# Latent keys of a hybrid diffusion step: an unrolled tile loop, three buffers, and ScalarE copying raw keys and queries out of PSUM two tiles ahead

## The chip, the cores and the metric

The kernel runs on one core of a Trainium2 chip. The metric is the device time of one execution in microseconds, and the median of several executions is compared. All data are float32. The core has TensorE (PE in the rows, its weight loads apart as PEld), VectorE (DVE), ScalarE (ACT), GpSimd (POOL) and SyncE (SP). Each runs its own queue of instructions in order, and they wait for each other by semaphores. TensorE writes only to PSUM.

## What is computed

The reference is a two-layer network over 128 context tokens and 2048 latent tokens. Each layer projects the tokens, runs a recurrent mixer, a neighbourhood attention and a latent attention, and projects back. The part touched here makes the keys, values and queries of the latent attention from a compressed form:

```
def mla_q(cq, l, P, rope):
    q = heads(rms_norm(cq, P['mla_cq_norm'][l]) @ P['mla_w_uq'][l], N_MLA)
    q = rms_norm(q, P['mla_q_norm'][l])
    if rope:
        q = jnp.concatenate([q[..., :MLA_NOPE], axial_rope(q[..., MLA_NOPE:])], -1)
    return q

def mla_kv(ckv_n, krope, l, P, rope):
    B, T, _ = ckv_n.shape
    k_nope = heads(ckv_n @ P['mla_w_uk'][l], N_MLA)
    k_r = jnp.broadcast_to(krope[:, :, None, :], (B, T, N_MLA, MLA_ROPE))
    k = rms_norm(jnp.concatenate([k_nope, k_r], -1), P['mla_k_norm'][l])
    if rope:
        k = jnp.concatenate([k[..., :MLA_NOPE], axial_rope(k[..., MLA_NOPE:])], -1)
    v = heads(ckv_n @ P['mla_w_uv'][l], N_MLA)
    return k, v
```

There are 6 heads. A key or query has 64 unrotated elements and 32 rotated ones (96 together), and each head's 96 are normalised by the root of their mean square and then multiplied by a weight vector. The rotated key part is the same for all heads before the division.

## The kernel before

`build` runs the phases one after the other, with a barrier of all engines behind each: the modulation once, and for each of the two layers the projection, the scans, the neighbourhood attention, the latent keys (`phase_latent_keys`, the one that is changed), the context attention, the latent attention and the output. The program is laid out once for a layer and a loop over `l` executes it twice. The latent keys' phase therefore occurs twice in the trace, from about 2000 us and from about 5190 us.

The phase handles 19 tiles of 128 tokens (`NKT`): two tiles of cached context, one of the prompt, 16 of the latent tokens. `over_key_tiles` hands each engine's body the tile and the one before it: 5 tiles are written out, and 14 go through a hardware loop of two tiles a turn. Buffers that DMAs fill or TensorE reads exist twice (`t.p`, the parity of the tile), while `sq`, `sums` and all PSUM tensors exist once. For one tile the engines do this:

- SyncE waits until the tile two before is normalised (`norm_done`) and then issues four loads: the compressed keys `ckvT`, the rotary key `krope`, the cosines and sines `rope`, and the compressed queries `cqT` (L1891 to L1898).
- TensorE (`products`) multiplies them by `w_uk`, `w_uv` and `w_uq` into `ps_k`, `ps_v` and `ps_q` (L2023 to L2027). It waits for `tile_in` (the loads), for `used` (VectorE has read `ps_k` and `ps_q` of the tile before) and for `v_done`. Then `turns` transposes the tile before, head by head, into `ps_kT` and `ps_qT` (L2038).
- ScalarE (`squares`) squares `ps_k`, `ps_q` and `krope` into `sq` and copies `ps_v` to the value store (L1931 to L1934), takes the square root of the sums (L1938), and then (`move`) copies the transposed keys and queries of the tile before out of PSUM (L1944, L1948).
- VectorE (`norms`) sums the squares for each head (L1971 to L1974), rotates the shared key part (L1976, L1963 to L1966), takes the reciprocal of the root (L1983), and then scales keys and queries straight out of PSUM (L1992, L1996), multiplies both by the norm weights (L1999, L2000) and rotates the queries' rotary part (L1963 to L1966 again, now on `qr`). A drain (an instruction that waits until VectorE's pipeline is empty) stands between dependent steps, and the last one raises `norm_done` (L2005).
- GpSimd stores the transposed queries to HBM (L1911).

`hold` adds one semaphore increment of the engine's own behind each wait; the order of all work is the order of the code.

Of the kernel before, what the change touches and what calls it, by code (L numbers as in the profile page):

```python
# [1822 lines left out]
def phase_latent_keys(core, l, keys):  # L1823


    nc, d, hold = core.nc, core.dram, core.hold
    H = N_MLA
    QW = H * MLA_D
    HALF = ROPE // 2
    with ExitStack() as mem:  # L1830
        def sb(name, shape):
# [7 lines left out]
        ckvT = sb("k_ckvT", [P, 2, P])  # L1839
        cqT = sb("k_cqT", [P, 2, 2, P])  # L1840
        krope = sb("k_krope", [P, 2, ROPE])
        rope = sb("k_rope", [P, 2, ROPE])
        sq = sb("k_sq", [P, D_MLA + QW])
        sums = sb("k_sums", [P, 3, 13])
        k_tok = sb("k_k_tok", [P, 2, H, MLA_D])
        q_tok = sb("k_q_tok", [P, 2, H, MLA_D])
        krope_sq = sb("k_krope_sq", [P, ROPE])
# [9 lines left out]
        const_in, ready = core.sem("k_const_in"), core.sem("k_ready")  # L1857
        tile_in = [core.sem(f"k_tile{p}_in") for p in range(2)]
        qT_out = [core.sem(f"k_qT{p}_out") for p in range(2)]
        product, sq_done, sum_done, root_done, v_done, norm_done, turn_done, moved = (  # L1860
            core.sem(f"k_{n}") for n in ("product", "sq_done", "sum_done", "root_done", "v_done", "norm_done", "turn_done", "moved"))
        used = core.sem("k_used")


        each = 4 * 16

        def in_before(t):
            return t.h * each

        def q_before(t):  # L1870

            return (t.h - 1) * 16

        with nc.Block() as block:
            @block.sync
            def _(sp):
                sp.dma_start(ident[:, :], d["ident"]).then_inc(const_in, 16)
                for name, to in (("w_uk", w_uk), ("w_uv", w_uv)):
                    sp.dma_start(to[:, :], d[name][bass.ds(l, 1), :, :].rearrange("a p n -> (a p) n")).then_inc(const_in, 16)
                sp.dma_start(w_uq[:, :, :], d["w_uq"][bass.ds(l, 1), :, :].rearrange("a (k p) n -> p (a k) n", p=P)).then_inc(const_in, 16)  # L1880
                for i, name in enumerate(("q_norm", "k_norm")):
                    sp.dma_start(norm_wt[:, i, :], d["mla_" + name][bass.ds(l, 1), :].broadcast_to([P, MLA_D])).then_inc(const_in, 16)

                def body(t, prev):
                    if t.j > 1:

                        sp.wait_ge(norm_done, t.n - 1)
                        hold(sp, "sp")
                    row = 0 if t.past else t.row
                    if t.past:  # L1890
                        sp.dma_start(ckvT[:, t.p, :], d["past_ckvT"][bass.ds(l, 1), :, t.j * P:(t.j + 1) * P]  # L1891
                                     .rearrange("a p n -> (a p) n")).then_inc(tile_in[t.p], 16)
                        sp.dma_start(krope[:, t.p, :], d["past_krope"][bass.ds(l * PAST + t.j * P, P), :]).then_inc(tile_in[t.p], 16)
                    else:
                        sp.dma_start(ckvT[:, t.p, :], d["feat_attn"][8 * P:9 * P, bass.ds(row, P)]).then_inc(tile_in[t.p], 16)
                        sp.dma_start(krope[:, t.p, :], d["krope_tok"][bass.ds(row, P), :]).then_inc(tile_in[t.p], 16)
                    sp.dma_start(rope[:, t.p, :], d["rope"][bass.ds(row, P), :]).then_inc(tile_in[t.p], 16)
                    sp.dma_start(cqT[:, t.p, :, :], d["feat_attn"][6 * P:8 * P, bass.ds(row, P)]  # L1898
                                 .rearrange("(k p) n -> p k n", p=P)).then_inc(tile_in[t.p], 16)
                over_key_tiles(sp, body)  # L1900

            @block.gpsimd
            def _(pool):
                nc.gpsimd.memset(keys.v[:, :, :, :], 1.0)
                nc.gpsimd.memset(eps[:, :], EPS).then_inc(ready, 1)

                def store(t):
                    if t.has_q:
                        pool.wait_ge(moved, t.n * 2 + 2)
                        hold(pool, "pool")  # L1910
                        pool.dma_start(d["mla_q"].rearrange("(h e) n -> e h n", e=MLA_D)[:, :, bass.ds(t.row, P)],  # L1911
                                       qT[:, t.p, :, :]).then_inc(qT_out[t.p], 16)

                def body(t, prev):
                    if prev:
                        store(prev)
                store(over_key_tiles(pool, body))

                pool.wait_ge(qT_out[0], 16 * 9)
                pool.wait_ge(qT_out[1], 16 * 8)  # L1920

            @block.scalar
            def _(act):
                def squares(t):
                    act.wait_ge(product, t.n + 1)
                    hold(act, "act")
                    if t.j > 0:

                        act.wait_ge(norm_done, t.n)
                        hold(act, "act")  # L1930
                    nc.scalar.activation(sq[:, 0:D_MLA], ps_k[:, 0:D_MLA], ACT.Square)  # L1931
                    nc.scalar.activation(sq[:, D_MLA:], ps_q[:, 0:QW], ACT.Square).then_inc(sq_done, 1)
                    nc.scalar.activation(krope_sq[:, :], krope[:, t.p, :], ACT.Square, accum_out=sums[:, 0, 12:13]).then_inc(sq_done, 1)
                    nc.scalar.activation(keys.v[:, bass.ds(t.dst, 1), :, 0:HD].rearrange("p a h e -> p (a h) e"),  # L1934
                                         ps_v[:, 0:D_MLA].rearrange("p (h e) -> p h e", e=HD), ACT.Copy).then_inc(v_done, 1)
                    act.wait_ge(sum_done, t.n + 1)
                    hold(act, "act")
                    nc.scalar.activation(sums[:, 1, 0:12], sums[:, 0, 0:12], ACT.Sqrt, scale=1.0 / MLA_D, bias=eps[:, :]).then_inc(root_done, 1)  # L1938

                def move(t):  # L1940

                    act.wait_ge(turn_done, t.n + 1)
                    hold(act, "act")
                    nc.scalar.activation(keys.kT[:, :, bass.ds(t.dst * P, P)], ps_kT[0:MLA_D, 0:H, :], ACT.Copy).then_inc(moved, 1)  # L1944
                    if t.j > 3:
                        act.wait_ge(qT_out[t.p], q_before(t))
                        hold(act, "act")
                    nc.scalar.activation(qT[:, t.p, :, :], ps_qT[0:MLA_D, 0:H, :], ACT.Copy).then_inc(moved, 1)  # L1948

                def body(t, prev):  # L1950
                    squares(t)
                    if prev:
                        move(prev)
                act.wait_ge(ready, 1)
                act.wait_ge(const_in, 16 * 6)
                move(over_key_tiles(act, body))

            @block.vector
            def _(dve):
                def rotate(x1, x2, o1, o2, tmp, cos, sin):  # L1960
# [5 lines left out]
                    nc.vector.tensor_tensor(o2, tmp[2], tmp[3], ALU.add)  # L1966

                def norms(t):
                    dve.wait_ge(sq_done, t.n * 2 + 2)
                    hold(dve, "dve")  # L1970
                    nc.vector.tensor_reduce(sums[:, 0, 0:6], sq[:, 0:D_MLA].rearrange("p (h e) -> p h e", e=HD), AX, ALU.add)  # L1971
                    nc.vector.tensor_reduce(sums[:, 0, 6:12], sq[:, D_MLA:].rearrange("p (h e) -> p h e", e=MLA_D), AX, ALU.add)
                    dve.drain()
                    nc.vector.tensor_scalar(sums[:, 0, 0:6], sums[:, 0, 0:6], sums[:, 0, 12:13], None, ALU.add).then_inc(sum_done, 1)  # L1974

                    nc.vector.tensor_tensor(kro[:, :], krope[:, t.p, :], norm_wt[:, 1, HD:MLA_D], ALU.mult)  # L1976
                    dve.drain()
                    cos, sin = rope[:, t.p, 0:HALF], rope[:, t.p, HALF:ROPE]
                    rotate(kro[:, 0:HALF], kro[:, HALF:ROPE], kro[:, 0:HALF], kro[:, HALF:ROPE],
                           [kr[:, i, :] for i in range(4)], cos, sin)  # L1980
                    dve.wait_ge(root_done, t.n + 1)
                    hold(dve, "dve")
                    nc.vector.reciprocal(sums[:, 2, 0:12], sums[:, 1, 0:12])  # L1983
                    if t.j > 1:

                        dve.wait_ge(turn_done, t.n - 1)
                        hold(dve, "dve")
                    dve.drain()
                    rk = sums[:, 2, 0:6].unsqueeze(2)
                    rq = sums[:, 2, 6:12].unsqueeze(2)  # L1990
                    kt, qt = k_tok[:, t.p, :, :], q_tok[:, t.p, :, :]
                    nc.vector.tensor_tensor(kt[:, :, 0:HD], ps_k[:, 0:D_MLA].rearrange("p (h e) -> p h e", e=HD),  # L1992
                                            rk.broadcast_to([P, H, HD]), ALU.mult)
# [20 lines left out]
            def _(pe):  # L2014
# [26 lines left out]
                def body(t, prev):  # L2041
                    products(t)
                    if prev:
                        turns(prev)
# [646 lines left out]
```

## Time and profile before

| | |
|---|---|
| median of three executions | 6496.98 us (6496.91 to 6500.18) |
| the profiled execution, its own time | 6508.53 us |
| its span, first to last instruction | 6507.1 us |
| mean granted TensorE clock | 0.944 of full speed |
| TensorE / VectorE / ScalarE / GpSimd busy, share of the span | 87% / 48% / 28% / 12% |

The shares are averages over phases with different limits, so they tell little of the phase that is changed. The chain that ended last, as the page gives it, covers only the last 4% of the span (the output phase). Since barriers separate the phases, a phase's length is read from its own rows. A stage's windows and its waits tell which engine is waited for there.

### The profile page before, as it was taken

Reading aid. Unit: us, or ns where it says so; the run is one execution under the profiler, and the core shown is the slowest. Engines: PE = TensorE matmul, PEld = TensorE weight load, DVE = VectorE, ACT = ScalarE, POOL = GpSimd, SP = SyncE. Lnnn points to the kernel's source line nnn. Section 1 sums busy time; section 2 is a strip of 40 time slices with the busy share of each in tenths; the row PEclk is TensorE's granted clock in tenths of the full one; section 3 lists DMA queues with packets and bytes.
Section 4 is the critical chain, followed back from the end, with each engine's and each line's share of the span. In section 5 each row is a group of like instructions: output and inputs, shape, how many; then the busy total and the mean of one; then the engine's idle time right before and its main releaser. Section 6 shows DMA issues by size and latency. Waiting matters only on the chain. (4 is left out here: it accounts for less than half of the span.)

```text
span 6507.1 us, 154864 instructions
## 1 busy us (share of the span) xinstructions
PE 5646.8 (87%) x66428; PEld 3472.0 (53%) x66428; DVE 3135.2 (48%) x7054; ACT 1854.2 (28%) x4224; POOL 804.4 (12%) x896
## 2 busy tenths in 40 slices
PE   5999995888896599997989999868889956999979
PEld 1444443888664355554434444458885633555544
DVE  0233333444564477775313333344446554777733
ACT  0111111333353244442111111123324422444411
POOL 0000001443230000000000000034323200000000
PEclk9999997999998799998999999979999977999989
DMA  7211112222211100002431111132212111000033
GB/s 249 97 48 52 48 49 83 83 82 76 75 54 35 42 15 13 12 13 84 145 135 51 48 56 52 45 102 76 80 54 82 49 37 33 11 13 14 11 137 118
DMA packets 336608, 416.23 MB, mean 64 GB/s; under 512 B 103638, under 2 KB 263638, under 8 KB 334926
## 3 DMA queue, kind: packets, MB, share of 16 engines
q1 hardware_dynamic: 317040, 332.27, 15.8%
q0 software_dynamic: 18864, 74.33, 3.5%
q8 instruction: 514, 8.42, 0.6%
q14 instruction: 142, 1.16, 0.1%
q10 hardware_dynamic: 48, 0.05, 0.0%
HBM read 263.23 MB, written 143.33 MB: 62 GB/s over the span
## 5 line engine op out<-in xcount | busy, mean ns | idle before, releaser
L585 PE MATMUL a_ps_p<-a_w,a_hT 128*128 128x512 f32 (+1 forms) x3808 | 1605.3, 582 | 0.6 <-DVE a_hT L439 0.6
L585 PEld LDWEIGHTS a_ps_p<-a_w,a_hT 128*128 128x128 f32 x3808 | 720.5, 190 | 847.7 <-issue 820.5
L2229 PE MATMUL t_ps_s<-l_kT_all,t_qT 96*32 96x288 f32 x12288 | 887.1, 414 | 15.2 <-DMA t_qT<-mla_q 15.2
L2171 DVE CUSTOM_DVE_ANT_0 t_raw<-t_ps_s,t_zero 128x576 f32<-128x576 f32 x768 | 566.3, 737 | 323.3 <-PE t_ps_s L2229 310.5
L2149 ACT ACTIVATE t_raw<-t_raw,t_top 128x576 f32<-128x576 f32 x768 | 586.0, 764 | 15.7
L2187 DVE STREAM_TRANSPOSE t_probsT<-t_raw 128x576 f32<-128x576 f32 x768 | 587.7, 766 | 0.1
L397 ACT ACTIVATE a_proj<-a_ps_p 128x512 f32<-128x512 f32 (+1 forms) x238 | 139.4, 586 | 1321.5 <-PE a_ps_p L585 1315.0
L2255 PE MATMUL t_ps_o<-t_probsT,l_v_all 128*64 128x128 f32 x6912 | 422.0, 276 | 77.8 <-DVE t_out L2197 77.8
L2527 PE MATMUL e_ps_y<-e_w,e_mT 128*128 128x512 f32 x1088 | 476.2, 596 | 13.8 <-DMA e_w<-w_out 13.8
L2229 PEld LDWEIGHTS t_ps_s<-l_kT_all,t_qT 96*32 96x32 f32 x12288 | 334.8, 110 | 286.2 <-issue 53.2
L2255 PEld LDWEIGHTS t_ps_o<-t_probsT,l_v_all 128*64 128x64 f32 x6912 | 379.4, 138 | 167.5 <-DVE t_probsT L2187 122.9
L2527 PEld LDWEIGHTS e_ps_y<-e_w,e_mT 128*128 128x128 f32 x1088 | 205.5, 191 | 260.5 <-issue 260.5
L467 DVE COPY a_cT<-a_ps_t 128x512 f32<-128x512 f32 x34 | 23.5, 692 | 587.9 <-PE a_ps_t L601 587.9
L439 DVE TENSOR_SCALAR a_hT<-a_ps_x,a_mod 128x128 f32<-128x128 f32 x272 | 89.8, 403 | 402.2 <-PE a_ps_x L563 402.2
L2143 ACT ACTIVATE t_top<-t_ps_m 128x4 f32<-128x4 f32 x192 | 33.3, 173 | 811.1 <-PE t_ps_m L2243 811.1
L828 POOL MEMSET s_M<- 128x512 f32 x2 | 1.0, 521 | 1996.3 <-POOLq L78 1996.3
L954 DVE COPY_PREDICATED s_wide<-s_lev_t,s_ps 128x256 f32<-128x256 int32 x408 | 157.1, 437 | 184.7 <-PE s_ps L1067 102.6
L848 ACT ACTIVATE s_XT<-s_ps 128x512 f32<-128x512 f32 x170 | 101.5, 597 | 502.6 <-PE s_ps L1067 502.6
L2128 POOL TENSOR_TENSOR t_spread<-t_fold,t_sums 128x128 f32<-128x128 f32 x192 | 72.3, 396 | 1378.9 <-ACT t_raw L2149 1378.9
L2023 PE MATMUL k_ps_k<-k_w_uk,k_ckvT 128*128 128x384 f32 x76 | 59.7, 889 | 196.6 <-DVE k_q_tok L1996 173.1
L2492 DVE TENSOR_TENSOR e_y<-e_ps_y,e_gate 128x512 f32<-128x512 f32 x68 | 47.0, 692 | 344.0 <-PE e_ps_y L2527 344.0
L1595 ACT ACTIVATE n_probs<-n_probs,n_top 128x832 f32<-128x832 f32 x192 | 188.1, 980 | 86.4 <-DVE n_top L1646 86.4
(296 smaller groups left out, 8416.7 us busy)
## 6 DMA issues: line engine op xcount, KB each, us to landing
s_feat<-conv_rwkv SPq DMA_DIRECT2D x68, 704.0 KB, 5.2
m_w<-w_mod SPq DMA_DIRECT2D x12, 2048.0 KB, 8.0
a_w<-w_in SPq DMA_DIRECT2D x12, 2048.0 KB, 18.7
conv_rwkv<-a_cv SPq DMA_DIRECT2D x34, 640.0 KB, 3.0
feat_attn<-a_fT SPq DMA_DIRECT2D x34, 576.0 KB, 3.5
a_x<-stream SPq DMA_DIRECT2D x34, 512.0 KB, 3.7
e_x<-stream POOLq DMA_DIRECT2D x34, 512.0 KB, 6.1
e_mix<-mix_tok SPq DMA_DIRECT2D x34, 512.0 KB, 5.5
```

The source lines that it names most:

```text
L397: nc.scalar.activation(proj[:, t % 2, lo:hi], ps_p[c % 4][:, 0:hi - lo], ACT.Copy).then_inc(proj_done, 1)
L439: nc.vector.tensor_scalar(hT[:, k, :], ps_x[k // 4][:, k % 4, :], mod[:, g, 1, k:k + 1], mod[:, g, 0, k:k + 1], ALU.mult, ALU.add).then_in ...
L585: mm = nc.tensor.matmul(ps_p[c % 4][:, 0:hi - lo], hT[:, k, :], w[:, k, lo:hi], start=(k == 0), stop=(k == KD - 1))
L848: copy = lambda o, i: nc.scalar.activation(o, i, ACT.Copy)
L954: last = nc.vector.copy_predicated(out[:, e, :, :].rearrange("p h c -> p (h c)"), mask.bitcast(I32), src(e))
L1595: nc.scalar.activation(probs[:, i % 3, e, :], probs[:, i % 3, e, :], ACT.Exp, scale=-1.0, bias=top[:, i % 2, e:e + 1], accum_out=sums[:, i ...
L2149: nc.scalar.activation(raw[:, u % N_RAW, j, :, :], raw[:, u % N_RAW, j, :, :], ACT.Exp, scale=-1.0, bias=top[:, u % 2, j:j + 1], accum_out ...
L2171: nc.vector.tensor_tensor_reduce(raw[:, u % N_RAW, j, :, :], ps_s[:, n % SLOTS, :, 0:HALF * W], zero[:, :, :], -1.0, 3.0e38, ALU.add, ALU. ...
L2187: nc.vector.transpose(probsT[:, u % N_T, :, j, :], raw[:, u % N_RAW, j, :, :].rearrange("p a (k c) -> p (a k) c", c=W)).then_inc(turned, 1)
L2229: mm = nc.tensor.matmul(ps_s[rows, n % SLOTS, a, 0:HALF * W], qT[:, t % 2, 2 * hp + e, j * W:(j + 1) * W], kT[:, a * HALF:(a + 1) * HALF, ...
L2255: mm = nc.tensor.matmul(ps_o[HD * e:HD * e + HD, 0:P], keys.v[:, k, 2 * hp + e, 0:HD], probsT[:, (2 * i + e) % N_T, k, :, :].rearrange("p ...
L2527: mm = nc.tensor.matmul(ps_y[tile.p][i][:, :], mT[:, tile.p, k, :], w[:, k, i * CHUNK:(i + 1) * CHUNK], start=(k == 0), stop=(k == KD - 1))
```

## The change

It replaces the two-tile loop by 19 tiles written out, with plain numbers for rows and semaphore values. `over_key_tiles` stays but isn't used here. The loads, `sq`, `sums`, `k_tok`, `q_tok` and `krope_sq` get three buffers (`NB`). ScalarE (`take`) now not only squares `ps_k` and `ps_q` but also copies both raw into `k_tok` and `q_tok`, so that PSUM is released (`k_read`, `v_done`, `q_read`) without VectorE. It does so for two tiles ahead of the root. TensorE runs the products two tiles ahead of the transposes. VectorE scales from SBUF and in place. Its multiplications by the 64 unrotated norm weights are gone: the product of the two weight vectors and the score's scale (`norm_col`, one value for each partition after the transposition) is applied by ScalarE as the scale of its copy of `ps_qT`, which leaves the scores between queries and keys unchanged. The 32 rotary weights of the queries are applied ahead of the rotation (L1990), and the rotation now stands ahead of the wait for the root. The constants are loaded in another order, `norm_col` with two loads of one element for each partition, and tiles 0 to 2 are loaded at once.

```diff
@@ SyncE
+                load(0)
                 for i, name in enumerate(("q_norm", "k_norm")):
...
+                sp.dma_start(ident[:, :], d["ident"]).then_inc(const_in, 16)
+                load(1)
...
+                        sp.dma_start(norm_col[0:HD, i:i + 1], d["mla_" + name][bass.ds(l, 1), 0:HD].rearrange("a e -> e a")).then_inc(col_in, 16)
+                load(2)
+                for t in tiles[NB:]:
+                    sp.wait_ge(norm_done, t - NB + 1)
+                    load(t)
@@ ScalarE
-                    act.wait_ge(product, t.n + 1)
-                    if t.j > 0:
-                        act.wait_ge(norm_done, t.n)
-                    nc.scalar.activation(sq[:, 0:D_MLA], ps_k[:, 0:D_MLA], ACT.Square)
...
+                    act.wait_ge(kv_done, t + 1)
+                    if t >= NB:
+                        act.wait_ge(turn_done, t - NB + 1)
+                        act.wait_ge(norm_done, t - NB + 1)
+                    nc.scalar.activation(sq[:, b, 0:D_MLA], ps_k[:, 0:D_MLA], ACT.Square)
+                    nc.scalar.activation(k_tok[:, b, :, 0:HD], ps_k[:, 0:D_MLA].rearrange("p (h e) -> p h e", e=HD), ACT.Copy).then_inc(k_read, 1)
+                    nc.scalar.activation(keys.v[:, dst_of(t), :, 0:HD], ps_v[:, 0:D_MLA].rearrange("p (h e) -> p h e", e=HD), ACT.Copy).then_inc(v_done, 1)
+                    act.wait_ge(q_done, t + 1)
+                    nc.scalar.activation(sq[:, b, D_MLA:], ps_q[:, 0:QW], ACT.Square)
+                    nc.scalar.activation(q_tok[:, b, :, :], ps_q[:, 0:QW].rearrange("p (h e) -> p h e", e=MLA_D), ACT.Copy).then_inc(q_read, 1)
...
+                    nc.scalar.activation(qT[:, t % 2, :, :], ps_qT[0:MLA_D, 0:H, :], ACT.Copy, scale=norm_col[:, 0:1]).then_inc(q_moved, 1)
...
+                take(0)
+                take(1)
+                for t in range(NKT + 1):
+                    if t < NKT:
+                        root(t)
+                    if t > 0:
+                        move(t - 1)
+                    if t + 2 < NKT:
+                        take(t + 2)
@@ VectorE
+                    nc.vector.tensor_tensor(qrope, qrope, norm_wt[:, 0, HD:MLA_D].unsqueeze(1).broadcast_to([P, H, ROPE]), ALU.mult)
...
-                    nc.vector.tensor_tensor(qt, ps_q[:, 0:QW].rearrange("p (h e) -> p h e", e=MLA_D),
-                                            rq.broadcast_to([P, H, MLA_D]), ALU.mult).then_inc(used, 1)
-                    dve.drain()
-                    nc.vector.tensor_tensor(kt[:, :, 0:HD], kt[:, :, 0:HD], norm_wt[:, 1, 0:HD].unsqueeze(1).broadcast_to([P, H, HD]), ALU.mult)
-                    nc.vector.tensor_tensor(qt, qt, norm_wt[:, 0, :].unsqueeze(1).broadcast_to([P, H, MLA_D]), ALU.mult)
-                    dve.drain()
...
+                    nc.vector.tensor_tensor(kt[:, :, 0:HD], kt[:, :, 0:HD], rk.broadcast_to([P, H, HD]), ALU.mult)
...
+                    nc.vector.tensor_tensor(qt, qt, rq.broadcast_to([P, H, MLA_D]), ALU.mult).then_inc(norm_done, 1)
@@ TensorE, products
+                    if t > 0:
+                        pe.wait_ge(k_read, t)
...
+                    if t > 0:
+                        pe.wait_ge(v_done, t)
...
+                    if t > 0:
+                        pe.wait_ge(q_read, t)
@@ TensorE, order
-                def body(t, prev):
-                    products(t)
-                    if prev:
-                        turns(prev)
+                for t in range(NKT + 2):
+                    if t < NKT:
+                        products(t)
+                    if t >= 2:
+                        turns(t - 2)
```

ScalarE's rows for one tile in the middle of the phase, before: `k_sq` are the squares, L1938 is the root, L1944 and L1948 copy the transposed tensors of the tile before.

```order
L1931 ACTIVATE k_sq<-k_ps_k 128x384
L1932 ACTIVATE k_sq<-k_ps_q 128x576
L1933 ACTIVATE k_krope_sq,k_sums<-k_krope 128x32
L1934 ACTIVATE l_v_all<-k_ps_v 128x6x64
L1938 ACTIVATE k_sums<-k_sums,k_eps 128x12
L1944 ACTIVATE l_kT_all<-k_ps_kT 96x6x128
L1948 ACTIVATE k_qT<-k_ps_qT 96x768
```

The same place of the changed kernel, from the root of a tile t to the end of `take(t + 2)`; the next row is the root of tile t + 1.

```order
L1944 ACTIVATE k_sums<-k_sums,k_eps 128x12
L1948 ACTIVATE l_kT_all<-k_ps_kT 96x6x128
L1956 ACTIVATE k_qT<-k_ps_qT,k_norm_col 96x768
L1934 ACTIVATE k_sq<-k_ps_k 128x384
L1935 ACTIVATE k_k_tok<-k_ps_k 128x6x64
L1936 ACTIVATE l_v_all<-k_ps_v 128x6x64
L1938 ACTIVATE k_sq<-k_ps_q 128x576
L1939 ACTIVATE k_q_tok<-k_ps_q 128x576
L1940 ACTIVATE k_krope_sq,k_sums<-k_krope 128x32
```

Two copies have come in (L1935, L1939), and the squares that stood ahead of a tile's own root now belong to the tile two later.

VectorE's rows of one tile after the change; before, they are L1971 to L2000 and the rotation behind them, as listed above.

```order
L1982 TENSOR_REDUCE k_sums<-k_sq 128x6
L1983 TENSOR_REDUCE k_sums<-k_sq 128x6
L1985 TENSOR_SCALAR k_sums<-k_sums 128x6
L1987 TENSOR_TENSOR k_kro<-k_krope,k_norm_wt 128x32
L1990 TENSOR_TENSOR k_q_tok<-k_q_tok,k_norm_wt 128x6x32
L1974 TENSOR_TENSOR k_kr<-k_kro,k_rope 128x16 x4
...
L1974 TENSOR_TENSOR k_qr<-k_q_tok,k_rope 128x96 x4
...
L1999 RECIPROCAL k_sums<-k_sums 128x12
L2003 TENSOR_TENSOR k_k_tok<-k_k_tok,k_sums 128x6x64
L2004 TENSOR_TENSOR k_k_tok<-k_kro,k_sums 128x6x32
L2006 TENSOR_TENSOR k_q_tok<-k_q_tok,k_sums 128x576
```

Both norm-weight products are gone, L1990 is new, and the queries' rotation stands ahead of the reciprocal, that is ahead of the wait for ScalarE's root.

## Rows read from the trace of the kernel before

**Rows 1.** Windows: busy time of each engine, granted clock, DMA share.

```profile
core 0: us, PE busy (x) PEld busy (x) DVE busy (x) ACT busy (x) POOL busy (x), PEclk, DMA share, GB/s
2008.00:2229.00 221.00, 134.05 (x437) 77.78 (x438) 114.15 (x396) 59.70 (x144) 11.02 (x15) 0.78 0.15 38
1200.00:1220.00 20.00, 16.67 (x460) 15.45 (x456) 8.28 (x15) 7.02 (x13) 8.62 (x9) 1.00 0.30 96
```

**Rows 2.** Waits from 2030 to 2230 us: total, times, longest.

```profile
ACT k_sq L1931 <- PE k_ps_q L2027: 121.7, 17, 7.9
DVE k_sums L1971 <- ACT k_krope_sq L1933: 80.4, 16, 5.7
PE k_ps_k L2023 <- DVE k_q_tok L1996: 79.7, 17, 4.8
```

**Rows 3.** Timeline: last VectorE instruction of the first and last tile, both layers.

```profile
2022.89 0.25 DVE L1966 TENSOR_TENSOR k_q_tok<-k_qr 128x96 f32<-128x96 f32 x1
...
2236.95 0.26 DVE L1966 TENSOR_TENSOR k_q_tok<-k_qr 128x96 f32<-128x96 f32 x1
...
5213.78 0.25 DVE L1966 TENSOR_TENSOR k_q_tok<-k_qr 128x96 f32<-128x96 f32 x1
...
5428.41 0.25 DVE L1966 TENSOR_TENSOR k_q_tok<-k_qr 128x96 f32<-128x96 f32 x1
```

**Rows 4.** Timeline: one tile in the middle of the first layer.

```profile
2157.24 0.49 ACT L1931 ACTIVATE k_sq<-k_ps_k 128x384 f32<-128x384 f32 x1 [6.57 <-PE k_ps_q L2027]
...
2157.63 0.65 ACT L1932 ACTIVATE k_sq<-k_ps_q 128x576 f32<-128x576 f32 x1
...
2158.62 0.55 DVE L1971 TENSOR_REDUCE k_sums<-k_sq 128x6 f32<-128x384 f32 x1 [4.41 <-ACT k_krope_sq L1933]
...
2160.27 0.31 ACT L1938 ACTIVATE k_sums<-k_sums,k_eps 128x12 f32<-128x12 f32 x1 [1.41 <-DVE k_sums L1974]
2160.31 0.43 DVE L1963 TENSOR_TENSOR k_kr<-k_kro,k_rope 128x16 f32<-128x16 f32 x4
2160.48 0.79 ACT L1944 ACTIVATE l_kT_all<-k_ps_kT 96x768 f32 x1
...
2161.07 0.23 DVE L1983 RECIPROCAL k_sums<-k_sums 128x12 f32<-128x12 f32 x1
...
2161.37 0.56 DVE L1992 TENSOR_TENSOR k_k_tok<-k_ps_k,k_sums 128x384 f32<-128x384 f32 x1
2161.85 0.35 DVE L1994 TENSOR_TENSOR k_k_tok<-k_kro,k_sums 128x192 f32<-128x192 f32 x1
2162.11 0.75 DVE L1996 TENSOR_TENSOR k_q_tok<-k_ps_q,k_sums 128x576 f32<-128x576 f32 x1
...
2162.96 0.56 DVE L1999 TENSOR_TENSOR k_k_tok<-k_k_tok,k_norm_wt 128x384 f32<-128x384 f32 x1
...
2163.01 1.62 PE L2023 MATMUL k_ps_k<-k_w_uk,k_ckvT 128*128 128x384 f32 x2 [4.66 <-DVE k_q_tok L1996]
...
2164.26 0.77 DVE L1963 TENSOR_TENSOR k_qr<-k_q_tok,k_rope 128x96 f32<-128x96 f32 x4
...
2165.28 0.25 DVE L1966 TENSOR_TENSOR k_q_tok<-k_qr 128x96 f32<-128x96 f32 x1
...
2165.80 0.33 SPq L1895 DMA_DIRECT2D k_ckvT<-feat_attn  x1
...
2167.32 0.38 SPq L1898 DMA_DIRECT2D k_cqT<-feat_attn  x1
...
2169.39 0.82 PE L2038 MATMUL k_ps_kT<-k_ident,k_k_tok 128*96 128x128 f32 x6
...
2169.83 0.49 ACT L1931 ACTIVATE k_sq<-k_ps_k 128x384 f32<-128x384 f32 x1 [7.87 <-PE k_ps_q L2027]
```

**Rows 5.** Loads and stores of the phase: count, KB each, us from issue to landing.

```profile
mla_q<-k_qT POOLq DMA_DIRECT2D x17, 288.0 KB, 3.2
k_cqT<-feat_attn SPq DMA_DIRECT2D x19, 128.0 KB, 2.2
```

More of the change, by code:

```diff
@@ L1829, in phase_latent_keys, with past, row_of, dst_of @@
     HALF = ROPE // 2
+    NB = 3
+    tiles = range(NKT)
+    def past(t):
+        return t < 2
+    def row_of(t):
+        return max(t - 2, 0) * P
+    def dst_of(t):
+        return t if t < 2 else OWN_TILE if t == 2 else t - 1
     with ExitStack() as mem:
@@ L1905, in _ @@
                 nc.gpsimd.memset(eps[:, :], EPS).then_inc(ready, 1)
[L1907 to L1914, printed above, removed]
-                    if prev:
-                        store(prev)
-                store(over_key_tiles(pool, body))
+                for t in tiles[2:]:
+                    pool.wait_ge(q_moved, t - 1)
+                    pool.dma_start(d["mla_q"].rearrange("(h e) n -> e h n", e=MLA_D)[:, :, row_of(t):row_of(t) + P],
+                                   qT[:, t % 2, :, :]).then_inc(qT_out[t % 2], 16)
                 pool.wait_ge(qT_out[0], 16 * 9)
@@ L1940, in move @@
-                def move(t):
[L1942 to L1948, printed above, removed]
@@ L2001, in norms @@
-                    dve.drain()
                     x1, x2 = qt[:, :, HD:HD + HALF], qt[:, :, HD + HALF:MLA_D]
@@ L2010, in _ @@
                 dve.drain()
-                over_key_tiles(dve, lambda t, prev: norms(t))
+                norms(0)
+                dve.wait_ge(col_in, 32)
+                nc.vector.scalar_tensor_tensor(out=norm_col[0:HD, 0:1], in0=norm_col[0:HD, 0:1], scalar=MLA_SCALE, in1=norm_col[0:HD, 1:2],
+                                               op0=ALU.mult, op1=ALU.mult).then_inc(col_done, 1)
+                for t in tiles[1:]:
+                    norms(t)
             @block.tensor
@@ L2015, in products @@
                 def products(t):
-                    pe.wait_ge(tile_in[t.p], in_before(t) + each)
-                    hold(pe, "pe")
-                    if t.j > 0:
-                        pe.wait_ge(used, t.n)
-                        pe.wait_ge(v_done, t.n)
-                        hold(pe, "pe")
-                    nc.tensor.matmul(ps_k[:, 0:D_MLA], ckvT[:, t.p, :], w_uk[:, :], start=True, stop=True)
-                    nc.tensor.matmul(ps_v[:, 0:D_MLA], ckvT[:, t.p, :], w_uv[:, :], start=True, stop=True)
@@ L2025, in products @@
-                    for a, b in ((0, CHUNK), (CHUNK, QW)):
+                    b = t % NB
+                    pe.wait_ge(tile_in[b], each * (t // NB + 1))
+                    if t > 0:
+                        pe.wait_ge(k_read, t)
+                    nc.tensor.matmul(ps_k[:, 0:D_MLA], ckvT[:, b, :], w_uk[:, :], start=True, stop=True)
+                    if t > 0:
+                        pe.wait_ge(v_done, t)
+                    nc.tensor.matmul(ps_v[:, 0:D_MLA], ckvT[:, b, :], w_uv[:, :], start=True, stop=True).then_inc(kv_done, 1)
@@ L2026, in products @@
+                    if t > 0:
+                        pe.wait_ge(q_read, t)
+                    for lo, hi in ((0, CHUNK), (CHUNK, QW)):
                         for k in range(2):
-                            mm = nc.tensor.matmul(ps_q[:, a:b], cqT[:, t.p, k, :], w_uq[:, k, a:b], start=(k == 0), stop=(k == 1))
-                    mm.then_inc(product, 1)
+                            mm = nc.tensor.matmul(ps_q[:, lo:hi], cqT[:, b, k, :], w_uq[:, k, lo:hi], start=(k == 0), stop=(k == 1))
+                    mm.then_inc(q_done, 1)
```

152 lines of the change are left out of this document (69 added, 83 removed).

## The prediction

> **What bounds the kernel now.** I looked first at the phase's windows. Between 2008 and 2229 us TensorE is busy 134 of 221 us, VectorE 114, ScalarE 60, and the DMA engines 15% [rows 1]. No engine is full, so something waits in a ring. The waits of the same stretch [rows 2] show it: over 16 or 17 tiles ScalarE waits 121.7 us for the products, VectorE 80.4 us for ScalarE's squares, and TensorE 79.7 us for VectorE's reading of `ps_q` (L1996). These are three sides of one triangle, and the three engines take turns.
>
> The timeline of a tile [rows 4] gives its sides. ScalarE starts at 2157.24, VectorE at 2158.62 (1.38 us later), `ps_q` is read by 2162.86, TensorE starts the next products at 2163.01, and ScalarE the next squares at 2169.83 (6.82 us later). Together 12.59 us for this tile. Over the phase, the last instruction of the first tile is at 2022.89 and of the last at 2236.95 [rows 3]: 214.1 us for 18 tiles, 11.9 us each, and 214.6 us in the second layer, also 11.9. The two ends of the phase (loads, first and last tile) lie outside that.
>
> **What the change does to each engine's tile.** I cut VectorE's tile by starts [rows 4]:
> - sums and shared key, 2158.62 to 2160.31: 1.69;
> - key rotation, 2160.31 to 2161.07: 0.76;
> - reciprocal and drain, to 2161.37: 0.30;
> - three scalings and drain, to 2162.96: 1.59;
> - two weight products and drain, to 2164.26: 1.30;
> - query rotation to its end at 2165.53: 1.27.
>
> Together 6.91 us. The change takes out the 1.30 and adds the multiplication of 128x192 (L1990). The nearest row is L1994, of the same number of elements, and from its start to the next start it took 0.26. With the last drain gone the scalings take some 0.1 less, and the rotation without its end in the open another 0.1. Sum: 6.91 - 1.30 + 0.26 - 0.2 = 5.67 us. I take the scalings from SBUF at what they took from PSUM: L1992 (PSUM) and L1999 (SBUF, same shape) both took 0.56 us. The Trainium skill ("VectorE: DVE Perf Modes", the section on the TRN2 errata for SBUF sources) lists a fixed cost of 120 cycles for VectorE from PSUM against 58 from SBUF. At the 0.96 GHz of the same page that would be an estimated 0.065 us less for each of two operations, 0.13 us a tile and 4.7 us in all 36 periods. The two rows show no such difference.
>
> ScalarE's tile gets two copies. Rows: 0.49 for 384 elements (three of these now), 0.65 for 576 (two), 0.79 for each transposed tensor (two), 0.31 for the root, and some 0.4 for the small square (0.99 from L1932's start to VectorE's start, less most of L1932). That is 5.1 us with no overlap; from L1931's start to L1932's it is only 0.39, so each overlaps by 0.1 and some 4.4 us are left. Each copy with a scale read from memory may take more, for which no row stands. A tenth or two would still leave ScalarE below VectorE's 5.67.
>
> TensorE's tile: its products ran from 2163.01 to 2169.39, 6.4 us, nearly all at the lower clock level (1.2 GHz), so 3.2 us at 2.4 GHz. Six transpositions took 0.82 us at the upper level, two such groups without overlap 1.6. So 4.8 us at 2.4 GHz and at most 9.6 at 1.2 GHz.
>
> **The rings that are left.** PSUM is now released by ScalarE right behind the products. What still ties the engines is that the load of tile t + 3 waits for the end of VectorE's tile t. From that end: 0.27 us to the first issue, 1.52 to the fourth [rows 4], 2.2 until it lands [rows 5], together 4.0; products 3.2; until ScalarE starts 0.44 (2169.39 to 2169.83); square and copy of the queries and the small square 1.5 (L1932's start to VectorE's start is 0.99, and another 576-wide copy comes in, about 0.55 with overlap). ScalarE runs `take(t + 3)` before the root of tile t + 2, so this root comes next, 0.4, and then VectorE's scalings, 0.30 + 1.5, until the end of tile t + 2. Sum 11.3 us for two tiles, 5.7 each. So the ring of loads is as long as VectorE's own work; none has slack for the other. I therefore put the period a little above both, at 5.8 us. Its bounds: 5.5 (all my drain allowances were too small) and 6.2 (each load 1 us later, as under the 288 KB stores, which now come twice as often).
>
> **The ends of the phase.** At the front, `take(1)` now stands ahead of the first root, and it needs the products of tile 1. The first tile's end therefore depends on how fast TensorE gets through two products; by the rows of one product, 6.4 slow or 3.2 fast, and two `take`s, that is at most 3 us later and at most 3 us earlier than now. I take 0. The constants' loads are in another order but the last one that the first tile needs is still about the tenth issue. At the back, the last transpositions, copies and the store are as before.
>
> **The sum.** 18 periods by (11.9 - 5.8) = 110 us in each layer, 220 in both. The profiled execution took 6508.5 us, which lies 11.5 above the median of 6497.0. The gain is a difference of waits, so I take it off the median: 6497 - 220 = **6277 us**. A measurement of this kernel can tell about 0.2% (13 us) from no change.
>
> **The rivals.**
> - *TensorE's clock becomes the bound.* Now the stage is granted 0.78 on average, with 4.7 us of idle time ahead of each tile's products [rows 1, 4]. If the lower level persisted, TensorE would need up to 9.6 us a tile and would itself be the bound: 36 x (11.9 - 9.6) = 83, 6414 us. Against it speaks that TensorE, when slow, would then be busy without a gap, and when fast has gaps of 1 us, not 4.7. In a stretch of the scans with 16.7 of 20 us busy, the same share as 4.8 of 5.8, the granted clock was 1.00 [rows 1]. Chance 0.06.
> - *The ring of loads is longer than I think,* by a part of the products at the lower clock (up to 3.2 us in the ring, half of that a tile) or by slow loads. Periods between 6.2 and 7.3: 36 x (11.9 - 6.7) = 187, 6310 us; the far end is 36 x 4.6 = 166, 6331 us. For it: there's no slack in my sum, and the clock has alternated up to now. Chance 0.17.
> - *VectorE's scalings are faster from SBUF,* as the rule above has it: 4.7 us less, 6272 us. Rows speak against it. Chance 0.03, and within the range anyway.
> - *The other side: written-out code costs more than the loop.* Each engine now runs 19 tiles of straight code where 14 came from a loop of two. If an engine had to wait for its instructions, the wait would come with each tile. To lose, it would have to reach 6.1 us a tile; at 6.5 us the time would be 6497 + 36 x 0.4 = 6511. The neighbourhood and projection phases are written out in the same way, and no row of this stage shows such a wait. Chance 0.01.
> - *The change does nothing,* because the triangle closes by another wait (ScalarE's order, `take(t + 2)` ahead of root t + 1, could tie VectorE to TensorE tile by tile). By the ring above, `take(t + 2)` needs only what VectorE finished with tile t - 1. Chance 0.01.
>
> **Chances and range.** Likeliest case, period 5.5 to 6.2: 0.72, its own range 6267 to 6292. With the longer ring 0.17, the slow clock 0.06, SBUF 0.03, the others 0.02. The range 6262 to 6325 lies 5 us under the shortest period (for scalings that are faster from SBUF) and leaves out the slow clock and the far end of the longer ring. Faster by over 0.2%: 0.97; within 0.2%: 0.015; slower: 0.015.
>
> **What the next profile should show.** (1) VectorE's last scaling (L2006) of the tiles 5.8 us apart and VectorE nearly without idle time, 5.67 us of work a tile. (2) TensorE's wait for VectorE at the products gone, and in its place one for the loads (`tile_in`), with some 1 us idle a tile. (3) Granted clock of the stage above 0.95. (4) ScalarE 4.4 us busy a tile and the root never late. (5) Scalings from SBUF of 0.56 and 0.75 us. (6) Both layers alike, all other phases unchanged. The prediction is wrong if the clock stays low, if the root waits behind `take`, or if the loads land later than 2.2 us after issue.

## The result and the profile after

| | before | after |
|---|---|---|
| median, measured together | 6498.58 us (4 runs) | 6265.51 us (4 runs, 6244.82 to 6270.85) |
| ratio | | 0.9635, 95% interval 0.9612 to 0.9657 |
| profiled execution, its own time | 6508.53 us | 6244.82 us |
| the latent keys' phase, first and second layer | 247.8 and 250.2 us | 133.6 and 134.1 us |

The phase's length is taken from GpSimd's first instruction in it (the fill of the value store) to its first in the next phase. It lost 230.2 us in both layers together, and the medians differ by 233. The two profiled executions differ by 264 us, and the other 33 us lie in phases that the change doesn't touch. The stretch from the first load of the projection to the neighbourhood attention's load of its identity matrix took 1553.7 and 1564.8 us before and 1547.1 and 1543.3 us after, which is 28 of the 33. Over the thirteen profiled executions of this study, of kernels that are alike there, it took between 1540 and 1565 us, so it is spread and not an effect. The profile after is the fastest of its four runs.

The windows of the phase's middle in both layers of the changed kernel. Columns as in [rows 1].

```profile
core 0: us, PE busy (x) PEld busy (x) DVE busy (x) ACT busy (x) POOL busy (x), PEclk, DMA share, GB/s
2018.00:2116.00 98.00, 81.02 (x396) 53.05 (x396) 89.60 (x365) 69.86 (x162) 11.76 (x16) 1.00 0.32 82
5070.00:5168.00 98.00, 80.85 (x396) 53.03 (x396) 89.28 (x364) 69.81 (x162) 11.75 (x16) 1.00 0.31 81
```

VectorE is busy 91% of the time where it was 52% [rows 1], and the granted clock is 1.00 where it was 0.78. The waits of the same stretch in the first layer (total, times, longest):

```profile
PE k_ps_k L2027 <- DMA k_cqT<-feat_attn: 12.9, 13, 2.1
ACT k_sq L1938 <- PE k_ps_q L2035: 13.4, 16, 0.9
ACT k_sq L1934 <- PE k_ps_v L2030: 11.9, 12, 2.7
DVE k_sums L1999 <- ACT k_sums L1944: 1.4, 3, 0.6
```

These 98 us hold about as many tiles as the 200 us of [rows 2]. The triangle is gone: TensorE no longer waits for VectorE ahead of the products but for loads, 12.9 us instead of 79.7, and VectorE's 80.4 us have shrunk to 1.4. The rows of VectorE's last scaling (L2006) in each layer answer to [rows 3]; the columns are shortest, median and longest duration in ns, and the first and the last start:

```profile
L2006 DVE TENSOR_TENSOR k_q_tok<-k_q_tok,k_sums x19: 750/752/754, 2014.5 to 2116.4; 128x576 f32<-128x576 f32 x19
L2006 DVE TENSOR_TENSOR k_q_tok<-k_q_tok,k_sums x19: 748/751/753, 5066.2 to 5168.3; 128x576 f32<-128x576 f32 x19
```

That is 101.9 and 102.1 us for 18 periods, 5.66 us each instead of 11.9. The single periods of the first layer are 5.51 to 5.64 us in 14 cases, and 5.87, 5.93, 6.14 and 6.18 in the others. The timeline shows an ordinary tile and one of the late ones:

```profile
2059.82 0.75 DVE L2006 TENSOR_TENSOR k_q_tok<-k_q_tok,k_sums 128x576 f32<-128x576 f32 x1
...
2060.49 0.55 DVE L1982 TENSOR_REDUCE k_sums<-k_sq 128x6 f32<-128x384 f32 x1
...
2060.60 0.32 SPq L1890 DMA_DIRECT2D k_ckvT<-feat_attn  x1
...
2060.96 1.42 SPq L1891 DMA_DIRECT2D k_krope<-krope_tok  x1
...
2062.44 0.43 DVE L1974 TENSOR_TENSOR k_kr<-k_kro,k_rope 128x16 f32<-128x16 f32 x4
...
2062.91 0.43 SPq L1893 DMA_DIRECT2D k_cqT<-feat_attn  x1
...
2063.12 0.76 DVE L1974 TENSOR_TENSOR k_qr<-k_q_tok,k_rope 128x96 f32<-128x96 f32 x4
...
2064.30 0.22 DVE L1999 RECIPROCAL k_sums<-k_sums 128x12 f32<-128x12 f32 x1
2064.59 0.56 DVE L2003 TENSOR_TENSOR k_k_tok<-k_k_tok,k_sums 128x384 f32<-128x384 f32 x1
...
2065.10 0.91 PE L2027 MATMUL k_ps_k<-k_w_uk,k_ckvT 128*128 128x384 f32 x2 [1.19 <-DMA k_cqT<-feat_attn]
...
2066.01 0.55 DVE L1982 TENSOR_REDUCE k_sums<-k_sq 128x6 f32<-128x384 f32 x1
...
2068.60 0.82 PE L2047 MATMUL k_ps_kT<-k_ident,k_k_tok 128*96 128x128 f32 x6
...
2068.80 0.65 ACT L1938 ACTIVATE k_sq<-k_ps_q 128x576 f32<-128x576 f32 x1 [0.85 <-PE k_ps_q L2035]
...
2070.09 0.30 ACT L1944 ACTIVATE k_sums<-k_sums,k_eps 128x12 f32<-128x12 f32 x1
...
2070.43 0.23 DVE L1999 RECIPROCAL k_sums<-k_sums 128x12 f32<-128x12 f32 x1 [0.54 <-ACT k_sums L1944]
```

From 2060.49 to 2066.01 is VectorE's tile without a wait, 5.52 us. The ring of the loads can be walked from the end of one tile (L2006 at 2059.82): VectorE ends at 2060.57, one of the four issues takes 1.42 us instead of 0.43, the products start at 2065.10 (4.5 us after VectorE's end), the transpositions behind them at 2068.60, ScalarE's squares at 2068.80, its root at 2070.09, and VectorE, two tiles on, has waited 0.54 us for that root.

### The profile page after: what moved, and what is told of

Same layout as the page of the kernel before. It is cut to its first block and busy times, and to the rows that moved or that the text cites. A ratio compares the mean times of both kernels' runs of the same rounds, so it can differ in the third digit from the quotient of the medians.

```text
span 6243.4 us, 153672 instructions
## 1 busy us (share of the span) xinstructions
PE 5548.6 (89%) x66428; PEld 3421.0 (55%) x66428; DVE 3091.6 (50%) x7020; ACT 1888.7 (30%) x4296; POOL 804.5 (13%) x896
## 5 line engine op out<-in xcount | busy, mean ns | idle before, releaser
L1067 PE MATMUL s_ps<-s_wide,s_X 64*64 64x64 f32 x4352 | 161.6, 225 | 52.8 <-DVE s_wide L954 51.6
```

What stands on the lines that cost most here:

```text
L1067: last = mm(out(e, dh)[t], left[t, e, dh, :], right[t, e, dh, :], start=True, stop=True)
```

## The experiments

All ratios are against runs of the kernel before in the same session; they are worked out from the single runs and can differ by 0.001 or so from the quotient of two medians. The phase's sum is that of both layers in the profiled execution; before it is 498.0 us.

| kernel | median us | ratio to before (95%) | phase, both layers |
|---|---|---|---|
| changed kernel again | 6266.27 | 0.9647 (0.9634 to 0.9661) | 267.6 |
| four buffers | 6262.27 | 0.9639 (0.9624 to 0.9654) | 264.9 |
| weights on VectorE again | 6302.81 | 0.9702 (0.9687 to 0.9717) | 309.2 |
| one tile ahead | 6293.74 | 0.9689 (0.9672 to 0.9706) | 296.2 |
| two buffers | 6600.75 | 1.0179 (1.0159 to 1.0199) | 619.5 |
| before, written out | 6475.56 | 0.9991 (0.9980 to 1.0002) | 496.1 |
| before, weights folded | 6481.23 | 0.9993 (0.9984 to 1.0002) | 497.9 |
| rotary key on GpSimd | 6246.38 | 0.9641 (0.9622 to 0.9660) | 258.3 |
| the same, stores on SyncE | 6232.48 | 0.9594 (0.9580 to 0.9609) | 235.7 |
| four buffers, stores on SyncE | 6249.31 | 0.9631 (0.9617 to 0.9645) | 260.9 |
| four buffers again | 6261.02 | 0.9640 (0.9627 to 0.9654) | 264.4 |

The first four ran in one session (before: 6498.1 us), the next four in a second (6487.7), the last three in a third (6490.9).

**The changed kernel again.**

> The changed kernel as it is, a second time. Theory 1: the latent keys' phase alone accounts for the gain (133.6 us instead of 247.8 in the first layer), so two more profiles agree on this phase within 1 us, and the median gain is 230 to 235 us. Rival: the scans and the projection are also faster by about 28 us, as in the first profile of the changed kernel, in every execution; then the gain would be near 260.

The phase came out at 267.6 us against 267.7, and the median gain at 231.9 us, not near 260. The rival is out: a kernel of before with its loop written out (below) took 1547.5 and 1545.0 us over projection and scans, nearly as little as the first profile of the changed kernel.

**Four buffers.** Edit:

```diff
-    NB = 3
+    NB = 4
...
                 load(2)
+                load(3)
```

> Four instead of three buffers (NB), so that the load of tile t + 4 waits for the end of tile t. Theory 1: VectorE's own 5.52 us set the period, and what is above it (5.66 on average, four tiles of 18 between 5.9 and 6.5) comes from loads that land late; then all periods are 5.5 to 5.55 and the phase is 18 x 0.14 = 2.5 us shorter in each layer, 5 us in all, with no wait for ScalarE's root. Theory 2: the ring of loads sets the period; with three tiles instead of two to share it, it would fall to VectorE's 5.5 as well, but the waits for DMA would have been in every tile. Rival: the late tiles come from DMA traffic of the stores and stay; no difference.

```profile
L2007 DVE TENSOR_TENSOR k_q_tok<-k_q_tok,k_sums x19: 748/750/752, 2019.1 to 2119.0; 128x576 f32<-128x576 f32 x19
L2007 DVE TENSOR_TENSOR k_q_tok<-k_q_tok,k_sums x19: 748/751/752, 5086.7 to 5186.6; 128x576 f32<-128x576 f32 x19
```

These rows of VectorE's last scaling give 99.9 us for 18 periods, 5.55 us. 14 of the 18 in the first layer are within 0.01 of 5.51, and behind the first tile there's no wait for the root any more. So VectorE's own work is 5.51 us. Of the 0.15 us between that and the 5.66 of three buffers, the ring of loads accounts for 0.11 to 0.12; 0.04 stays with four. The phase is 2.6 us shorter in both layers together than in the repetition (3.2 in the run of the third session); in the medians that is 4.0 us and not resolved, as the intervals overlap. What is left at 5.87 us in one tile of each layer isn't explained by a wait on another engine: 0.4 us of it stand in VectorE's row as idle time in which it waited for nothing that the profile shows.

**Weights on VectorE again.** Edit:

```diff
-                    nc.vector.tensor_tensor(qt, qt, rq.broadcast_to([P, H, MLA_D]), ALU.mult).then_inc(norm_done, 1)
+                    nc.vector.tensor_tensor(qt, qt, rq.broadcast_to([P, H, MLA_D]), ALU.mult)
+                    dve.drain()
+                    nc.vector.tensor_tensor(kt[:, :, 0:HD], kt[:, :, 0:HD], norm_wt[:, 1, 0:HD].unsqueeze(1).broadcast_to([P, H, HD]), ALU.mult)
+                    nc.vector.tensor_tensor(qt[:, :, 0:HD], qt[:, :, 0:HD], norm_wt[:, 0, 0:HD].unsqueeze(1).broadcast_to([P, H, HD]), ALU.mult).then_inc(norm_done, 1)
...
-                    nc.scalar.activation(qT[:, t % 2, :, :], ps_qT[0:MLA_D, 0:H, :], ACT.Copy, scale=norm_col[:, 0:1]).then_inc(q_moved, 1)
+                    nc.scalar.activation(qT[:, t % 2, :, :], ps_qT[0:MLA_D, 0:H, :], ACT.Copy).then_inc(q_moved, 1)
```

> The changed kernel with the 64 unrotated norm weights multiplied by VectorE again (two products of 128x384 behind the scalings, drain ahead), and no scale in ScalarE's copy. Theory 1 (VectorE sets the period): each period gets 1.0 to 1.1 us longer, 6.6 us, 36 to 40 us in all. Theory 2 (ring of loads of two tiles sets it): the products stand in the ring once in two tiles, 0.5 us a period, 18 us in all.

It is 36.5 us slower than the changed kernel in the same session, and the commonest period is 6.61 us instead of 5.51. The full 1.10 us of added work stand in each period: theory 1. In the first layer the granted clock was 0.91 (2025 to 2135 us) and the mean period 6.76 us, in the second 0.99 (5110 to 5220 us) and 6.66 us.

**Before, weights folded.** The counterpart: the same work taken out of the kernel before, by the same scale in ScalarE's copy.

```diff
-                    nc.vector.tensor_tensor(kt[:, :, 0:HD], kt[:, :, 0:HD], norm_wt[:, 1, 0:HD].unsqueeze(1).broadcast_to([P, H, HD]), ALU.mult)
-                    nc.vector.tensor_tensor(qt, qt, norm_wt[:, 0, :].unsqueeze(1).broadcast_to([P, H, MLA_D]), ALU.mult)
+                    nc.vector.tensor_tensor(qt[:, :, HD:MLA_D], qt[:, :, HD:MLA_D], norm_wt[:, 0, HD:MLA_D].unsqueeze(1).broadcast_to([P, H, ROPE]), ALU.mult)
```

> The kernel before with only the norm weights changed: the unrotated ones are applied as the scale of ScalarE's copy of the transposed queries, VectorE keeps the 32 rotary ones. VectorE has 0.9 to 1.1 us less work a tile. Theory 1: in the kernel before this work lies behind the point at which TensorE is released (L1996), off the triangle, so nothing changes (within 3 us), although the same work cost 36 us when it was put back into the changed kernel. Rival: less VectorE work helps here too, by up to 38 us.

The ratio is 0.9993 with 1 inside the interval, and the phase 497.9 us against 498.0. About 1 us of VectorE's work for each tile is worth nothing before the change and 36.5 us after it. The waits from 2030 to 2230 us show why: TensorE waits for the query scaling as long as in [rows 2], and what VectorE saved it waits longer for the squares, 101.4 us instead of 80.4.

```profile
DVE k_sums L1975 <- ACT k_krope_sq L1937: 101.4, 17, 6.7
PE k_ps_k L2029 <- DVE k_q_tok L2000: 79.8, 17, 4.9
```

**Before, written out.** Edit, in `over_key_tiles`:

```diff
-    with eng.Fori(0, (NKT - 5) // 2) as i:
...
+    for j in range(5, NKT):
+        body(make(j), make(j - 1))
```

> The kernel before with the two-tile loop of the latent keys written out, and nothing else. Theory 1: the loop costs nothing, since its registers and branches lie in the waits of the triangle; no difference (within 3 us). Rival: the written-out code takes a part of the gain, more than 5 us.

No difference that the measurement tells: the interval of the ratio holds 1, the phase is 1.9 us shorter (the two layers of before differ by 2.4), and the two medians, measured together, differ by 12 us with a spread of more than 20 in each. The loop does cost VectorE something in its shadow: the key rotation and what follows to the reciprocal took 0.69 us in three of the tiles ahead of the loop, 0.75 or 0.76 in all 14 of the loop, and 0.68 or 0.69 in those same 14 here.

**One tile ahead.** Edit:

```diff
                 take(0)
-                take(1)
...
-                    if t + 2 < NKT:
-                        take(t + 2)
+                    if t + 1 < NKT:
+                        take(t + 1)
...
-                for t in range(NKT + 2):
+                for t in range(NKT + 1):
...
-                    if t >= 2:
-                        turns(t - 2)
+                    if t >= 1:
+                        turns(t - 1)
```

> The changed kernel with products and ScalarE's copies one tile ahead instead of two (three buffers kept). Theory 1: VectorE's next tile then waits for a chain behind its own previous tile's end: transpositions 1.3, products 3.5, from q_done to the squares 1.6, period 6.4 to 6.8, 27 to 40 us slower than the changed kernel. Rival: one tile ahead is enough to hide all, and the period stays 5.7.

It is 27.5 us slower than the changed kernel, but not by the mechanism alone that I had summed up. The two layers of one execution fell apart. The windows of their middles:

```profile
2025.00:2125.00 100.00, 80.85 (x399) 54.28 (x399) 86.35 (x343) 69.93 (x165) 11.02 (x15) 1.00 0.31 80
5115.00:5215.00 100.00, 82.97 (x357) 55.32 (x355) 74.67 (x297) 63.75 (x147) 10.60 (x15) 0.88 0.29 75
```

In the first layer the period was 6.03 us at a granted clock of 1.00; in the second it was 6.94 at 0.88, mostly as 5.79 and 7.94 in turn. TensorE waited for VectorE ahead of its transpositions in both, as these waits of the first and second layer show (the first is of 2025 to 2120 us, the second of 5115 to 5215):

```profile
PE k_ps_kT L2046 <- DVE k_q_tok L2005: 17.8, 16, 1.6
...
PE k_ps_kT L2046 <- DVE k_q_tok L2005: 16.9, 7, 2.4
```

The first layer has 16 gaps of about 1.1 us and the clock stayed up; the second has 7 of 2.4, and the clock fell in every other tile. Which came first can be read where the layers part, behind the first tile. TensorE had waited 3.48 us in both, and only the level at which it went on differs:

```profile
2021.33 0.86 PE L2046 MATMUL k_ps_kT<-k_ident,k_k_tok 128*96 128x128 f32 x6 [3.48 <-DVE k_q_tok L2005]
...
5095.84 1.52 PE L2046 MATMUL k_ps_kT<-k_ident,k_k_tok 128*96 128x128 f32 x6 [3.48 <-DVE k_q_tok L2005]
```

In the second layer the products behind it ran slow, VectorE got its tile late, and the next gap was 2.5 us. So the lower clock came ahead of the first long gap here, and from then on a stretch at the lower level and a long gap followed each other. Why the level differed behind the same wait stays open. That is the clock rival of the prediction, in a kernel that gives it an opening. Two tiles ahead is thus worth 0.4 us a tile by itself and 1.3 where the clock falls.

**Two buffers.** Edit: `NB = 2`, and `load(2)` left to the loop.

> The changed kernel with two buffers (NB = 2) instead of three, order of work unchanged. Theory 1: what the third buffer buys is that load, products and copies of a tile may run while VectorE is on the two before; with two, the load of tile t + 2 waits for the end of tile t, and the copies of t + 2 for its transpositions, which stand behind the products of t + 2. Ring for one tile: load 4.0, products 3.3, transpositions 1.3, copies 2.6, root 0.7, scalings 1.8, sum 13.5 to 14 us, more if TensorE falls to the lower clock. Then it is slower than the kernel before (11.9), 6540 to 6600 us. Rival: two ahead and the release of PSUM by ScalarE are enough and the period stays under 7 us (6310 us).

It is 1.8% slower than the kernel before. The periods are 15 to 17 us, longer than my 13.5 to 14, which had TensorE at the upper clock; it was granted 0.71 (2030 to 2280 us). The waits of the same stretch name the ring:

```profile
ACT k_sq L1933 <- PE k_ps_qT L2046: 180.0, 15, 12.7
DVE k_sums L1998 <- ACT k_sums L1943: 157.0, 15, 11.3
...
PE k_ps_k L2026 <- DMA k_cqT<-feat_attn: 138.8, 16, 9.0
```

The new order of work needs its third buffer: without it ScalarE's copies, which stand ahead of a root that VectorE needs, wait for transpositions that stand behind products that wait for a load.

**The shared rotary key on GpSimd.** Four buffers, and this on GpSimd's queue; VectorE waits for `kro_done` ahead of its scalings:

```diff
+                def key_rope(t):
+                    b = t % NB
+                    pool.wait_ge(tile_in[b], each * (t // NB + 1))
...
+                    nc.gpsimd.tensor_tensor(ko, krope[:, b, :], norm_wt[:, 1, HD:MLA_D], ALU.mult)
+                    pool.drain()
...
+                        nc.gpsimd.tensor_tensor(kr[:, i, :], x, y, ALU.mult)
```

> Four buffers, and the shared rotary key part (its weights and rotation, seven small instructions) computed by GpSimd instead of VectorE. Theory 1: VectorE sets the period at 5.51 us with four buffers and loses 0.78 us of work; then TensorE, with 3.5 us of products and 1.3 of transpositions, is next at 4.8, so the period becomes 4.8 to 5.1, 16 to 26 us faster than four buffers alone: 6236 to 6246 us. Rival 1: GpSimd's seven instructions take longer than 5.5 us a tile and set the period, which makes it slower. Rival 2: another ring (ScalarE's order) holds 5.5 and nothing changes.

It was rival 1 in a milder form: the first three periods are 4.7 to 4.8 us, and from there on, when GpSimd has begun to issue stores, they are 5.4 to 5.5. The phase is 6.6 us shorter than with four buffers, but the ratio to before is the same (0.9641 and 0.9639), where I had expected 16 to 26 us. The timeline:

```profile
2063.46 0.76 POOL L1939 DMA_DIRECT2D mla_q<-k_qT  x1 [0.59 <-issue]
...
2064.22 0.40 POOL L1924 TENSOR_TENSOR k_kro<-k_krope,k_norm_wt 128x32 f32<-128x32 f32 x1
...
2067.09 0.78 POOL L1927 TENSOR_TENSOR k_kr<-k_kro,k_rope 128x16 f32<-128x16 f32 x4 [2.46 <-issue]
...
2068.51 0.56 DVE L2021 TENSOR_TENSOR k_k_tok<-k_k_tok,k_sums 128x384 f32<-128x384 f32 x1 [0.76 <-POOL k_kro L1930]
```

Between the first product and the next, where only a drain stands, GpSimd was idle for 2.46 us. Its first tiles, which it does ahead of any store, show the same place without one:

```profile
2009.44 0.25 POOL L1924 TENSOR_TENSOR k_kro<-k_krope,k_norm_wt 128x32 f32<-128x32 f32 x1 [0.16 <-issue]
2009.84 0.76 POOL L1927 TENSOR_TENSOR k_kr<-k_kro,k_rope 128x16 f32<-128x16 f32 x4
```

That is 0.40 us from start to start instead of 2.87. The idle time at this drain was 0.14 or 0.15 us in the four tiles of each layer without a store ahead, and 2.2 to 2.8 us in the 15 with one.

**The same with the stores on SyncE, and its controls.** SyncE issues the store of tile t behind the loads of tile t + 4:

```diff
+                    s = t - NB
+                    if s >= 2:
+                        sp.wait_ge(q_moved, s - 1)
+                        sp.dma_start(d["mla_q"].rearrange("(h e) n -> e h n", e=MLA_D)[:, :, row_of(s):row_of(s) + P],
+                                     qT[:, s % 2, :, :]).then_inc(qT_out[s % 2], 16)
```

> Four buffers, shared rotary key part on GpSimd, and the stores of the queries issued by SyncE instead of GpSimd. Theory 1: with the stores on GpSimd its drain behind a store took 2.4 us, and GpSimd set a period of 5.5 us; without stores its tile is under 3 us, so VectorE's work of about 4.75 us or TensorE's of 4.8 sets the period: 4.8 to 5.0, the phase 118 to 122 us in each layer instead of 130, and 18 to 25 us faster than four buffers alone. Rival: another ring (TensorE's transpositions behind the products, or SyncE's longer queue that now holds five issues a tile) keeps the period at 5.4.

> Control for it: four buffers and the stores on SyncE, with the rotary key part left on VectorE. Theory 1: VectorE sets the period, 5.51 us, so no difference to four buffers (within 3 us). Rival: the stores on GpSimd cost VectorE something, or on SyncE they make loads late; then it differs by more.

> Four buffers again, on the same chip as these two: phase 131 to 133 us in each layer, 4 to 6 us faster than three buffers were against their own runs of before, about 235 us faster than before.

The period is 4.81 us in both layers and the phase 117.6 and 118.1 us. The kernel is 28.5 us faster than four buffers in the same session, the intervals of the ratios lie apart, and it beats both kernels of this study. The window of the first layer:

```profile
2025.00:2105.00 80.00, 78.47 (x389) 53.16 (x388) 72.61 (x228) 68.69 (x165) 30.22 (x105) 1.00 0.36 92
```

TensorE is now busy 78.5 of 80 us: it is the bound. The control with only the stores moved has VectorE's old period (5.56 us) and a phase of 260.9 us against 264.4, the ends of the phase 1.8 us shorter in each layer. So the gain comes from both parts together. With the stores on SyncE the drain's idle time is 0.13 to 0.15 us in all tiles of both layers. That a store ahead lengthens it is thus shown twice, within one execution and between two kernels; what it waits for inside GpSimd no run shows.

## Why the prediction was right or wrong

The direction, the mechanism and the bound were right, and the size came out short: 220 us forecast, 230 in the phase and 232 to 233 in the medians. The ratio 0.9635 puts the time at 6260 us for a kernel before of 6497, 2 us below my range; the absolute median of 6265.5 and the repetition (0.9647, or 6268) lie inside it.

- *What bounds the kernel now:* right. The triangle vanished in the kernel in which ScalarE releases PSUM, and cutting VectorE's work outside it was worth nothing (weights folded), nor was writing out the loop. No run has the release alone, with the old order and buffers, so what it is worth by itself isn't shown; two buffers lost more than the whole gain, and one tile ahead 27.5 us of it.
- *VectorE's tile, 5.67 us:* measured 5.52. Of the terms, sums, shared key and the new multiplication were exact (1.95). The key's rotation took 0.68 instead of 0.76, since 0.07 of the 0.76 belong to the hardware loop (above) and I counted them as work, and the scalings 1.42 instead of 1.49.
- *SBUF against PSUM:* the scalings from SBUF took 0.56 and 0.75 us (L2003, L2006), what they took from PSUM [rows 4]. The Trainium skill's lower fixed cost from SBUF ("VectorE: DVE Perf Modes", the section on the TRN2 errata) isn't seen here, and the rows decide.
- *ScalarE below VectorE:* right, 69.9 of 98 us busy, 4.0 us a tile where I had 4.4. The copy with a scale from memory (L1956) took 0.89 us on average against 0.80 for the plain one (L1948). The Trainium skill ("ScalarE: Activation LUTs", What ACT_TABLE_LOAD costs) gives 93 ns for such an operand; the rows agree.
- *The ring of loads, 11.3 us for two tiles:* right within 0.1. Its parts after: 4.1 from VectorE's end to the products, 3.5 products, 0.2, 1.3 to the root, 0.3, 1.8, together 11.2, which is just above 2 x 5.52 = 11.04. That the sum fits so well is partly luck: the products took 3.5 where I had 3.2, and from their end to the root it was 1.5 where I had 1.9. Four buffers took the ring out and left 5.55.
- *The period, 5.8 us:* this step failed in size. I had put it 0.13 us above two numbers of which one, VectorE's 5.67, was already 0.15 too long. It measured 5.66 and 5.67 us, so the 18 periods gave 112.2 and 112.5 us a layer instead of 109.8.
- *The ends of the phase, "I take 0":* the second step that failed. The phase less its 18 periods is 5.5 us shorter, both layers together. The first tile ended 1.2 and 2.9 us earlier after the phase's start; the last tile's copies and barrier took 0.8 and 0.6 us less. Of the first tile's gain, 0.4 and 1.4 us are an earlier start of the first product, 0.7 and 0.8 VectorE's tile, 7.1 us long instead of 7.8, and the rest lies between the two. I had weighed only TensorE's side there and left out that VectorE's work shrinks in this tile too. `take(1)` ahead of the first root cost little, since TensorE went on with the second product at once and was at the upper level in it (granted 1.00 from 2006.5 us).
- *The clock as the bound:* out for this kernel (1.00 in both layers), and real for its neighbours, with 0.88 one tile ahead and 0.71 with two buffers.
- *Written-out code costs more than the loop:* out, except perhaps for the 0.4 us in one tile of a layer.

The two sizes, 5.1 us in the periods and 5.5 at the ends, are the whole difference between the 219.6 us of my sum and the 230.2 measured.

## What to carry to other kernels

When several engines wait for each other in turn, the price of an instruction is zero or its full duration, and which of them it is depends on whether it lies in the ring: about 1 us a tile of work on the norm weights cost nothing before the change and 36 us after it. Releasing a shared buffer by copying it away at once, together with more buffers and a deeper order of work, was worth 230 us here, where shortening an engine's work was worth nothing; but the deeper order needs its buffers, and one too few made it slower than the start. After such a change look for the ring that is next (here the loads, 0.1 us a tile, then VectorE, then GpSimd behind its own stores, then TensorE) and take the ends of the phase into the sum, not only its periods.

## What the runs showed of the hardware that was not expected

- The projection and scans, the same code in every kernel, took 1540 to 1565 us from one execution to the next. The rest of a profiled execution, without this stretch and the changed phase, took 2885 to 2892 us in all thirteen. A run's spread of 10 to 20 us comes largely from the stretch, so a phase's own length in the trace resolves what medians of four or five runs don't.
- In one execution the same code had a granted clock of 1.00 in one layer and 0.88 in the other (one tile ahead), with a period of 6.03 and 6.94 us. The layers parted behind a wait of the same 3.48 us.
- At a GpSimd drain with a store issued ahead of it the engine was idle 2.2 to 2.8 us, against 0.14 at the same drain without one, in the same execution or where SyncE issued the stores, and it decided the period of the whole phase.
